# A mixture-of-experts and two-layer decoder kernel: five token groups in two passes, seven-product gate projection, earlier output projection and reordered seams

## The edit

- The expert with five groups goes through in passes of three and two. The third group of such a pass accumulates in banks 7 and 6, its second hidden tile is turned at other steps of the next pass, and TensorE turns the first group's hidden tile right behind the pass's first matmul.
- The last scatter of the expert stage begins when a quarter of the last result is there, not all of it.
- The squares for the final norm of block 1 go from ScalarE to VectorE, and their row sums stand behind the first tile of the projection. The DMA queue waits for the new x before it fills the second ring slot of block 2.
- Of the eight units of the gate projection z, six use seven products.
- The first output tile of layer 0's output projection is begun inside the last two steps of sliding attention, for the eight of its 16 row tiles that don't come from attention.
- In the state-space layer the rows of heads 0 to 3 are made before the barrier, TensorE runs filler matmuls ahead of the barrier, the small products behind it change their order and banks, and the post-norm and residual updates move from in front of the 32 tiles' convolutions to between them.

```diff
+    if n == 5 and sum(CAPACITY[:at]) % CHUNK <= 3:
+        return [3, 2]
...
+WIDE_ITEMS = [n for n, item in enumerate(ITEMS) if n > 0 and len(item[1]) == 3]
+for _n in WIDE_ITEMS:
+    assert not ITEMS[_n][3] and not any((quad_due(_n), chunk_due(_n)))
+    assert ITEMS[_n][1][0] // CHUNK % 2 == 1 and len(ITEMS[_n + 1][1]) == 2 and chunk_due(_n + 1) is None
+LAST_OF_THREE = [ITEMS[n][1][2] for n in WIDE_ITEMS]
...
+    if g in LAST_OF_THREE:
+        return 7
     return 3 if TRIPLE and g == 2 else 4 + g % 2
 
 
+def third_bank(n):
+
+    return 6 if n in WIDE_ITEMS else 3
+
+
 def turned_at(n):
 
+    if n - 1 in WIDE_ITEMS:
+        return (None, 1, 4)
     return (1, 5, 7) if n == 1 else (1, 3)
...
+Z_SEVENS = 6
...
-        def project_seven(pe, at, n_units, a):
+        def project_seven(pe, at, n_units, a, wsum, usum):
...
-        def project_deep_seven(pe, at, parts, kt, x, base, first, done, a):
+        def project_deep_seven(pe, at, parts, kt, x, base, first, done, a, begun=None):
...
-                o = out_bank(pe, at)
+                o = begun if out == 0 and begun is not None else out_bank(pe, at)
                 for part in range(parts):
                     s = slot_filled(pe, at)
                     for k in range(2 * kt // parts):
                         row = part * kt + k
+                        if out == 0 and begun is not None and row < kt:
+                            continue
...
+                if j == 1:
+                    sp.wait_ge(sem("x2_ready"), KT)
...
+                        if n == NI - 1 and q < 3:
+                            ins.then_inc(sem("ys_ready"), 1)
...
-                    act.activation(sqb[:, k, META:], xT[:, k, :], ACT.Square, scale=fin_w[:, k:k + 1]).then_inc(sem("squares"), 1)
...
-            for n in range(2, ST):
+            for n in range(2, 4):
                 o, free = tile_out(act, at, n % 2 == 1)
                 act.activation(zs[:, n, LATE:], o[:, LATE:L], ACT.Silu).then_inc(free, 1)
+
+            def z_silu(n):
+                for c in (n, n + 1):
+                    act.activation(zs[:, c, LATE:], zs[:, c, LATE:], ACT.Silu)
+
+            for i in range(Z_SEVENS):
+                first_of(zs[:, 4 + 2 * i, LATE:], LATE)
+                if i >= 1:
+                    act.wait_ge(sem("seven_read"), at.seven - 1)
+                    z_silu(2 + 2 * i)
+            act.wait_ge(sem("seven_read"), at.seven)
+            z_silu(2 + 2 * Z_SEVENS)
...
+                for n in WIDE_ITEMS:
+                    if c % 2 == 1 and ITEM_OF[c * CHUNK] > n + 1:
+                        dve.wait_ge(sem("w2_item"), n + 1)
...
+                if i == 2 and n in WIDE_ITEMS:
+                    dve.wait_ge(sem("gathered"), NLEAD + 4 * (g // CHUNK + 1))
...
+            for k in range(KT):
+                dve.wait_ge(sem("x2_ready"), k + 1)
+                dve.scalar_tensor_tensor(out=sqb[:, k, META:], in0=xT[:, k, :], scalar=fin_w2[:, k:k + 1], in1=xT[:, k, :],
+                                         op0=ALU.mult, op1=ALU.mult).then_inc(sem("squares"), 1)
...
-            at.ub += KT
+            unit_halves(LATE, zhalf)
+            z_unit = first_unit["w_l1"] + 2
+            weight_sums(z_unit, zsum)
+            weight_sums(z_unit + 1, zsum)
...
+            for n in range(2, 4):
+                tile_skip(at, n % 2 == 1)
+            for i in range(Z_SEVENS):
+                n = 4 + 2 * i
+                seven_into(zs[:, n:n + 2, LATE:], zs_at + n * L + LATE, L, LATE)
+                if i + 2 < Z_SEVENS:
+                    weight_sums(z_unit + i + 2, zsum)
             dve.wait_ge(sem("dt_step"), 7)
             chain(dve.tensor_tensor(dec3[0:META, :, :], bank[0:META, 3, :].rearrange("p (h t) -> p h t", h=SH),
                                     csc[0:META, 2, :].unsqueeze(2).to_broadcast([META, SH, META]), ALU.add))
             dve.tensor_scalar(dec3[0:META, :, :], dec3[0:META, :, :], 0.0, None, ALU.min).then_inc(sem("dt_step"), 1)
-            post_inverse(0)
-            for k in range(KT):
-                restore(k, 0)
...
+                if n == 0:
+                    post_inverse(0)
+                elif n <= KT:
+                    restore(n - 1, 0)
...
+                    if q == QUADS - 1 and o % 2 == 0:
+                        pe.wait_ge(sem("ys_ready"), GROUPS + o // 2)
...
+                if g - 1 in LAST_OF_THREE:
+                    pe.wait_ge(sem("ys_ready"), g)
...
+                    if k == 0 and g in LAST_OF_THREE:
+                        pe.wait_ge(sem("ys_ready"), ITEMS[n - 2][1][-1] + 1)
+                    elif k == 0 and g >= 2 and hidden_bank(g) > 3:
...
+                if n in WIDE_ITEMS:
+                    turn_hidden(ITEMS[n][1][0])
+                    pe.wait_ge(sem("ht_ready"), ITEMS[n][1][2] + 1)
...
-                    if k >= 2:
+                    if at.post and k >= 2:
...
-                        row_sum(KT - 2)
-                        row_sum(KT - 1)
+                        for k in range(KT - 2 if at.post else 0, KT):
+                            row_sum(k)
...
+            def mix_rows(o, rows):
+
+                s = slot_filled(pe, at)
+                for k in rows:
+                    pe.wait_ge(sem("lru_mixed"), k + 1)
+                    pe.matmul(o[:, 0:L], ring[:, s, k * P:(k + 1) * P], mix[:, k, :], start=(k == 0), stop=False)
...
+                if j == 8:
+                    mix_out = out_bank(pe, at)
+                    mix_rows(mix_out, range(0, 5))
+                if j == 9:
+                    mix_rows(mix_out, range(5, KT))
...
-            project(pe, at, ST // 2 - 1, lambda k: ub[:, k, LATE:], L, a=LATE)
+            project(pe, at, 1, lambda k: ub[:, k, LATE:], L, a=LATE)
+            at.halves += 1
+            pe.wait_ge(sem("dt_step"), 2)
+            project_seven(pe, at, Z_SEVENS, LATE, zsum, zhalf)
 
             pe.wait_ge(sem("dt_step"), 4)
+            pe.wait_ge(sem("seven_read"), at.seven - 1)
...
+            pe.wait_ge(sem("dt_step"), 8)
+            ssm_rows((0, 1))
+            for b in range(NL):
+                pe.wait_ge(sem(f"bank_read{b}"), at.out // NL)
+            ssm_rows((2, 3))
+            stay_busy(5, 4)
+            phase(pe, 5)
...
+            ssm_ready(0)
+            ssm_ready(4)
```

More of the change, by code:

```diff
@@ L72 @@
 NI = len(ITEMS)
+assert len(ITEMS[-1][1]) == 1
 ITEM_OF = {g: n for n, (_, gs, _, _) in enumerate(ITEMS) for g in gs}
@@ L863, in program @@
         fin_w2 = sb("fin_w2", [P, KT])
-        fin_w = sb("fin_w", [P, KT])
         fin_inv = sb("fin_inv", [P, KT])
@@ L970, in program @@
         Place.at = second
+        zs_at = Place.at
         zs = take(ST, L)
+        zsum = take(SUMS, 4, UW // 4, at=Place.at)
+        zhalf = take(4, KT // 2, L // 2, at=Place.at + SUMS * UW)
         STATE_ROOM = (Place.at, Place.at + 4 * KT * ((L - LATE) // 2))
@@ L1254, in sqrt_table @@
                 act.activation(lamc[:, 6:7], cst("eps"), ACT.Sqrt)
-            act.activation(fin_w[:, :], fin_w2[:, :], ACT.Sqrt)
+            sqrt_table()
             act.wait_ge(sem("merged"), 1)
@@ L1315, in results @@
                         continue
-                    b, col = (7, i * 256) if i < 2 else (3, 0)
+                    b, col = (7, i * 256) if i < 2 else (third_bank(n), 0)
                     for q in range(4):
@@ L1471, in seven_first, with first_of @@
             def seven_first(b, a):
+                first_of(up[:, b, 0, 2 + a:], a)
+            def first_of(dst, a):
                 h = (L - a) // 2
@@ L1477, in seven_first @@
                 act.wait_ge(sem("unit_used"), at.unit)
-                act.activation(up[:, b, 0, 2 + a:].rearrange("p (l t) -> p l t", l=2),
+                act.activation(dst.rearrange("p (l t) -> p l t", l=2),
                                bank[:, low, 0:h].unsqueeze(1).to_broadcast([P, 2, h]), ACT.Copy).then_inc(sem("seven_first"), 1)
@@ L1614, in _ @@
             for c, (t0, n) in enumerate(TOK):
-                act.activation(csc[0:n, c, :], bank[0:n, 2, c * 64:c * 64 + SH], ACT.Copy, scale=-1.0)
+                act.activation(csc[0:n, c, :], bank[0:n, 5, c * 64:c * 64 + SH], ACT.Copy, scale=-1.0)
                 if c < 2:
-                    act.activation(csp[:, 1 - c, :], bank[:, 2, c * 64:c * 64 + SH], ACT.Copy)
-                ins = act.activation(dtc[0:n, c, :], bank[0:n, 2, c * 64 + SH:c * 64 + 2 * SH], ACT.Copy)
+                    act.activation(csp[:, 1 - c, :], bank[:, 5, c * 64:c * 64 + SH], ACT.Copy)
+                ins = act.activation(dtc[0:n, c, :], bank[0:n, 5, c * 64 + SH:c * 64 + 2 * SH], ACT.Copy)
             ins.then_inc(sem("dt_step"), 1)
@@ L1635, in _ @@
             conv_silu(CT - 1)
-            phase(act, 5)
+            arrive(act)
+            act.activation(lamc[:, 7:8], cst("eps"), ACT.Exp)
+            act.wait_ge(sem("phase"), 4 * 5)
             def ssm_square(n):
@@ L2202, in _, with unit_halves @@
             at.seven = 0
-            def unit_halves(a):
```

(70 more changed lines are left out.)

6 lines of the change are left out of this document (removed).

## What the kernel has to compute

```python
# block 1: mLSTM and differential attention, then the experts
x = x + g2 * moe_ffn(modulate(rmsnorm(x, norm2_g), sh2, sc2), router_w, router_b, w1, b1, w2, b2)
#   32 experts, top 4 of them for each of 256 tokens:
#   h = x[tok] @ w1[e] + b1[e]; act = min(h_glu, 7) * sigmoid(1.702 h_glu) * (clip(h_lin) + 1)
#   y = segment_sum((act @ w2[e] + b2[e]) * gate)
x = rmsnorm(x, final_norm_g)

# block 2: 16 meta tokens in front, 272 tokens, two layers
h = concatenate([meta, x])
for mixer, pre, post, f_pre, f_post, w_up, conv_w, w_down in layers:
    h = h + rms_norm(mixer(rms_norm(h, pre)), post)
    h = h + rms_norm(conv_ffn(rms_norm(h, f_pre), w_up, conv_w, w_down), f_post)

def griffin_swa_mixer(u, ...):                      # layer 0
    gate, xr, q, k, v = split(u @ w_in)
    y_a = gelu(gate) * rg_lru(causal_dwconv(xr), ...)
    y_b = swa_sink_alibi(q, k, v, sinks)            # sliding attention, window 128
    return concatenate([y_a, y_b], axis=-1) @ w_out

def mamba2_mixer(u, ...):                           # layer 1
    z, xbc, dt = split(u @ w_in)                    # 2048, 4096 and 32 columns
    xs, bs, cs = split(silu(causal_dwconv(xbc)))
    dt = softplus(dt + dt_bias)
    y = ssd_chunked(xs, dt, -exp(a_log), bs, cs) + d_skip * xs
    return group_rms_norm(y * silu(z)) * gate_norm @ w_out
```

## Where the time went without the edit

| | before |
|---|---|
| time, median of 3 | 2552.4 us (2549.09 to 2552.83) |
| profiled execution: time, span | 2548.19 us, 2546.4 us |
| TensorE busy | 2336.7 us, 92% |
| VectorE busy | 1067.9 us, 42% |
| ScalarE busy | 536.2 us, 21% |
| read from HBM | 605.18 MB, 238 GB/s over the span |
| mean granted TensorE clock | 0.968 |

### Its profile

The page is one execution under the profiler, slowest core; times in us unless marked ns, Lnnn a source line. Parts: engine busy times, 40 slices in busy tenths (PEclk is TensorE's granted clock), DMA queues, the critical chain, the costliest instruction groups (busy, mean ns, idle before and its releaser), DMA issues.

```text
span 2546.4 us, 34566 instructions
## 1 busy us (share of the span) xinstructions
PE 2336.7 (92%) x13918; PEld 1589.8 (62%) x13918; DVE 1067.9 (42%) x2319; ACT 536.2 (21%) x1308; POOL 60.1 (2%) x78
## 2 busy tenths in 40 slices
PE   7999998899998989879887777989999999999998
PEld 4898865685342433323332224869899888778998
DVE  3555656612211111102111012684875425776873
ACT  3000113502121112111111112452111211432110
POOL 1000000000000000000000000100000000010000
PEclk9999999999999999989998898999999999999999
DMA  8122352157999998999999997313433433214432
GB/s 340 67 104 99 146 217 97 50 201 268 404 419 421 418 421 360 407 421 421 421 420 421 421 421 299 132 67 133 147 141 114 178 143 139 83 73 143 151 122 108
DMA packets 86995, 608.53 MB, mean 239 GB/s; under 512 B 9568, under 2 KB 11744, under 8 KB 16144
## 3 DMA queue, kind: packets, MB, share of 16 engines
q1 hardware_dynamic: 86224, 602.49, 59.6%
q0 software_dynamic: 608, 3.78, 0.4%
HBM read 605.18 MB, written 1.05 MB: 238 GB/s over the span
## 4 chain that ended last, share of the span: by engine, by line
PE 71%; SPq 11%; DMA 11%; DVE 4%; issue 2%; ACT 2%; POOL 0%; DVEq 0%; POOLq 0%; ACTq 0%
PE bank L571 19%; SPq L1061 11%; PE bank L2680 9%; PE bank L691 7%; PE bank L3022 6%; DMA ring<-in_w_e 5%; PE bank L603 5%; DMA arena<-in_w_e 4%; PE bank L3027 3%; PE bank L3046 3%; PE bank L671 3%; PE bank L3055 1%; PE bank L2766 1%; PE bank L3222 1%; PE bank L2795 1%
## 5 line engine op out<-in xcount | busy, mean ns | idle before, releaser
L571 PE MATMUL bank<-arena,ring 128*128 128x272 f32 (+2 forms) x2176 | 495.7, 388 | 5.1 <-DMA ring<-in_w_proj 2.5
L571 PEld LDWEIGHTS bank<-arena,ring 128*128 128x128 f32 x2176 | 411.7, 191 | 77.1 <-DMA ring<-in_w_proj 2.8
L2055 DVE TENSOR_TENSOR arena<-bank,arena 128x256 f32<-128x256 f32 x56 | 23.7, 424 | 786.3 <-PE bank L2997 762.4
L3022 PE MATMUL bank<-arena 128*64 128x512 f32 x616 | 148.0, 611 | 8.3 <-DMA arena<-in_w_e 8.2
L2195 DVE SCALAR_TENSOR_TENSOR arena<-arena,par 128x272 f32<-128x272 f32 (+1 forms) x296 | 148.8, 503 | 10.5
L3027 PE MATMUL bank<-arena 128*32 128x512 f32 x800 | 115.9, 668 | 35.6 <-DMA arena<-in_w_e 35.5
L2680 PE MATMUL bank<-arena 128*128 128x256 f32 (+1 forms) x704 | 130.2, 341 | 0.0
L2680 PEld LDWEIGHTS bank<-arena 128*128 128x128 f32 x704 | 114.5, 191 | 11.6
L691 PE MATMUL bank<-arena 128*128 128x136 f32 (+2 forms) x912 | 105.7, 277 | 0.0
L3022 PE MATMUL bank<-ring,arena 128*64 128x512 f32 x416 | 100.9, 616 | 5.0 <-DMA ring<-in_w_e 4.9
L691 PEld LDWEIGHTS bank<-arena 128*128 128x128 f32 x912 | 104.7, 191 | 0.0
(11 more groups left out here) (512 smaller groups left out, 3334.9 us busy)
## 6 DMA issues: line engine op xcount, KB each, us to landing
arena<-in_w_e SPq DMA_DIRECT2D x207, 1024.0 KB, 25.9
ring<-in_w_e SPq DMA_DIRECT2D x151, 1024.0 KB, 25.9
ring<-in_w_up SPq DMA_DIRECT2D x44, 1024.0 KB, 4.8
ring<-in_w_l SPq DMA_DIRECT2D x37, 1024.0 KB, 4.8
con<-in_w_e SPq DMA_DIRECT2D x26, 1024.0 KB, 26.1
ring<-in_w_ada SPq DMA_DIRECT2D x24, 1024.0 KB, 6.2
ring<-in_w_proj SPq DMA_DIRECT2D x24, 1024.0 KB, 5.6
ring<-in_w_down SPq DMA_DIRECT2D x32, 704.0 KB, 4.1
```

What stands on the lines that cost most here:

```text
L571: mm = pe.matmul(o[:, a:n], ring[:, s, k * 256 + c * P:k * 256 + (c + 1) * P], rhs(k), start=(k == 0), stop=(k == KT - 1))
L3022: mm = pe.matmul(bank[q * PAIR:(q + 1) * PAIR, hidden_bank(g), :], xe[:, (g // CHUNK) % 2, k, s:s + PAIR], w[:, (2 * i + q) * 512:(2 * i + ...
```

## Timing with the edit

New time over old: 0.9921, so faster.

The changed kernel takes 2530.7 us (median of four, 2530.5 to 2531.2) against 2551.5 us before (also a median of four): 0.9921 of the time, 95% interval 0.9906 to 0.9935, so 16.6 to 24.0 us less. The profiled executions are 2531.2 us after and 2548.2 us before; their spans differ by 17.0 us, and it is these 17.0 us that these two traces can account for. The profiled execution of before lies 3.3 us under its median. The granted clock is 0.973 on average after, 0.968 before.

What follows compares the result with a forecast made beforehand. Weight loads at 421 GB/s bound the expert stage, TensorE around its five-group expert; 7 + 4 + 3.5 + 3.5 + 3 = 21 us off 2552.4 gave 2531 us. Range: nothing won in the expert stage to all 11.3 with the rest.

Steps and rivals of the forecast that it cites:

- Step 1: Expert stage, five-group expert: two passes return weight slots earlier, matmul work unchanged; 7 of 11.3 us lost loading counted.
- Step 2: Gate projection: six seven-product units save 0.71 us each, 4.3 us, with VectorE keeping up; counted as 4 us.
- Step 3: End of sliding attention: eight output-projection matmuls, half a plain unit, move into TensorE's 5.6 us idle time; 3.5 us.
- Step 4: Seam behind the experts: eight ScalarE squares leave the path, where TensorE idles 4.4 us; counted as 3.5 us.
- Step 5: Start of the state-space heads: idle 5.4 of 15 us, part hidden by early rows; counted as 3 us.
- The other side: Three-group pass makes TensorE wait, late VectorE holds back seven-product units: some 28 us, ending at 2559 us; slower 0.04.

## Review

### Why the prediction was right in its sum and wrong in most of its terms

The forecast was 2531 us, from five gains of 7, 4, 3.5, 3.5 and 3 us; the kernel took 2530.7 us. The total came out because the terms missed in both directions, and that it met the median to 0.3 us is luck: the five stretches add up to 17 us in the traces, not to 21.

**The measured outcome's main cause** is TensorE's idle time being shortened or filled at two seams, with the granted clock staying at full speed there: 7.5 us at the end of sliding attention and 4.5 us behind the experts, 12.0 of the 17.0 us by which the two traces differ (6.0 and 5.9 us against a second trace of the kernel before). With the output projection put back behind attention that stretch took 25.4 us instead of 17.8 (the kernel 2535.4 us instead of 2530.7), and with the DMA queue's wait taken out the seam took 25.6 us instead of 21.4 (the kernel 2536.1 us). The gate projection adds 3.9 us.

**Step 1, the experts: 7 us counted, 1 to 4 measured.** The step reasoned that loading lost 11.3 us around the five-group expert because TensorE was busy throughout, and that giving the slots back earlier saves most of it. The first half is what the rows show. The second half sized the saving by the earlier return and by "the matmul work stays the same". TensorE still bounds the stretch: it was busy 57.6 of 60 us, and the load rate went from 342 to 358 GB/s only. And it got slower: from a landmark ahead of the five-group expert to the scatter product behind it (966.65 to 1055.99 us in the trace of before) TensorE took 89.3 and 89.7 us in the kernel before, 89.0 with the old passes put back, and 92.4 to 94.1 us in the five traces with passes of three and two. In the old order the pair's second matmul took 7.02 us and the single group's 3.59; in a pass of three, where 64-wide and 32-wide matmuls alternate, the two took from 1023.57 to 1036.03 us, 12.5 us instead of 10.6:

```profile
1023.57 1.03 PE L3117 MATMUL bank<-ring,arena 128*64 128x512 f32 x4
1024.53 0.64 PE L3126 MATMUL bank<-ring,arena 128*32 128x256 f32 x8
1025.10 1.08 PE L3117 MATMUL bank<-ring,arena 128*64 128x512 f32 x4
1026.11 0.64 PE L3126 MATMUL bank<-ring,arena 128*32 128x256 f32 x8
...
1040.38 0.64 PE L3066 MATMUL bank<-con,arena 128*128 128x128 f32 x4 [2.45 <-ACT arena L1342]
```

The Trainium skill, page "TensorEngine Tiling (Array Packing)", section Key Properties, says that switching the tiling mode drains TensorE; the trace agrees, with 1.9 us over about 16 switches, 0.12 us each if all of it is theirs, which no run isolates. The wait of 2.45 us in the last line, for ScalarE's four evictions of the third group, is the other new cost, and behind it the clock fell in three of the five traces, the changed kernel's among them (0.97 over the 60 us; 93.9 to 94.1 us for TensorE's stretch, against 92.4 where the clock held). With passes of two, one and two put back the load stretch took 179.5 us, with three and two 177.1 to 178.6, before 180.8 and 180.9; the medians, 2530.3 and 2530.7 us, show no difference.

**Step 2, the gate projection: 4 us counted, 3.9 measured.** Six units at 6.25 instead of 6.99 us; VectorE kept up in the steady part and delayed only the third unit, by some 0.3 us. This term was read from rows of the same operation at the same width, and it is the only one that held in mechanism and size.

**Step 3, the end of attention: 3.5 us counted, 7.5 measured.** The step priced the moved matmuls at full clock and didn't read the granted clock of the window it used, 0.78. Before, TensorE idled 2.6, 2.1 and 0.6 us there, and the matmuls between and behind ran slower: 9.11 us for an output tile that takes 7.33 us at full clock. Dummy matmuls in the same gaps, with nothing moved, brought the stretch from 25.4 to 21.0 us at a clock of 1.00. So 4.4 us are the clock (2.8 us by the second trace of the kernel before, where the stretch took 23.8 us) and 3.2 us the moved work. What the step named, work moved into idle time, was right at 3.2 us for 3.5; the clock, the larger part in the first trace, was missing, and so the term was half of its size.

**Step 4, the seam behind the experts: 3.5 us counted, 4.5 measured, and for the wrong reason.** The step gave the gain to the eight squares that left ScalarE. With those still on VectorE and only the DMA queue's wait undone, 4.1 of the 4.5 us were lost again, so the squares, the finer scatter and the reordered row sums have some 0.4 us between them in this comparison. They may be worth more where the wait stands: the scatter's product began 0.5 instead of 1.6 us after the last evictions, with and without the wait, and without it TensorE only stood longer behind that product. The squares alone were not put back. What the wait does is to keep the DMA engines free while TensorE passes the branch around the overflow loop of the experts. In the five traces with the wait one packet of instruction queue q14 comes 2 to 3 us behind the one of q8 before it; in the three without it comes 5 to 7 us behind. In the changed kernel the DMA engines moved 16 GB/s in the microsecond of that packet, without the wait 442 GB/s. TensorE then stands on "issue" (it waits for nothing that the profile shows) for 3.9 us, and block 2 begins 2.2 us later; the clock falls too (0.87), and the first tile takes 6.6 us where the next of its size takes 3.7. That the packet is TensorE's code was not shown by itself: it is inferred from the order of the packets and the matmul, which starts 4.4 to 5.4 us behind the packet's microsecond in all eight traces. The Trainium skill, page "Runtime: NRT & Kernel Launch", section Instruction fetch mechanics, says that a taken branch out of the fetched pages must wait for a DMA of the target page; the trace agrees, with the packet and the stall behind it.

**Step 5, the start of the heads: 3 us counted, 2.6 gained and 3.0 given back.** In three traces where the clock held (one with dummy matmuls in the gap), the 32 tiles and the heads took 181.6 us instead of 184.1; in two others they took 183.3. In the profiled execution of the changed kernel the clock fell to 0.51 at the start of the output projection, behind a gap of 2.37 us that was the same before without a fall, and the stretch came to 184.6 us. The step looked at the stall that the change attacks and not at the next gap behind it.

**The other side**, the prediction's way to a slower kernel, was set at 2559 us: TensorE waiting for banks and turned tiles in the wide pass, and VectorE late for the seven-product units, 28 us together. The waits of the wide pass were there, 0.75 and 2.45 us, a tenth of that, but the load stretch got shorter all the same; the seven-product units followed each other without waiting for VectorE in the stretch shown, since its step-size chain ended at 2029.6 us and its first output step at 2031.2 us, as TensorE came to the third unit.

**Left open:** the medians differ by 20.8 us, the traces by 17.0. The interval of the ratio holds both. Two profiled executions of the kernel before both lie 2 to 3 us under its median, so what the others lose wasn't seen; a clock that falls elsewhere would do it, but that is only argued. The squares on VectorE, the finer scatter, the seven-product units and the changes at the start of the heads weren't undone one by one.

### What to carry to other kernels

A gap of two or three microseconds between matmuls has two prices, the idle time and the clock of the matmuls behind it; the granted clock of the row says whether the second one is being paid, and a run with dummy matmuls in the gap measures it. Here 3.7 us of matmuls that moved into such gaps took 6.0 to 7.5 us off the stretch. Where an engine jumps over a block of code, try keeping bulk prefetches back until it has arrived: the cheapest line of this change, one wait on the DMA queue, gave 4 us.

### What the runs showed of the hardware

- The clock doesn't follow the last gap alone. The same instructions behind the same gap of 2.37 us ran at full clock in the kernel before (both executions) and in two variants, and at 0.51 in the changed kernel; in two more variants the twelve small matmul records took their 1.14 us and only the eight behind them were slow, 3.7 us. The Trainium skill, page "TensorE: Matmul & The Clock Gate", section What's actually happening, says that the gate passes half or all of the pulses, 1.2 or 2.4 GHz, and that its watch on activity runs freely and doesn't restart with the kernel; the trace agrees with the two levels, 0.51 and 1.00 for the same code, and no run here shows that the free running is what decides between them.
- One fall of the clock inside a stage at the pace of the weight loads can cost as much as the whole gain of a change there: with 0.89 instead of 1.00 from 640 to 700 us, the load that was issued at 701.8 us in the changed kernel was issued at 707.5 us, 5.7 us later.
- A wait between transfers can shorten a program: with the prefetch held back for up to 5 us no later load came too late, and TensorE began block 2 sooner, 5.9 instead of 8.1 us after the last evictions.
